# Gated attention in chunks of 128 tokens with decays taken from each chunk's middle, and both directions in one score tile

## The diff under test

The chunks are 128 tokens long instead of 64, so a direction has three carried states instead of seven. The running sum of the log decays is taken over a chunk as before, and then the sum at the chunk's middle is subtracted from it; `gla_qd` and `gla_ki` are the exponentials of the centred sum and of its negative. The state is kept with the decay from one chunk's middle to the next chunk's middle in it, so that `gla_ki` also serves for the chunk products and `gla_ke` is gone. Both directions' scores of a head go into one tile, `gla_att`: ScalarE copies the forward scores, VectorE overwrites them with the backward ones where the mask says so, and one matmul for each token tile then applies both. ScalarE copies the turned keys and scales each new state by its decay, VectorE adds the next product. The outputs stay in PSUM, where ScalarE squares them and VectorE normalises them head by head. The keys and scores of the next head are issued ahead of the outputs of a head. The banks have fixed roles and the waits are by semaphores of their own. Elsewhere the change joins some semaphores into one another (for the subkeys, the final gain and some of the later block's signals), which leaves the order of the work as it was; the mask constant is half as large.

```diff
-GLA_H, GLA_DV, GLA_C = 4, 256, 64
+GLA_H, GLA_DV, GLA_C = 4, 256, 128
+GLA_STEPS = S // GLA_C - 1
+GLA_MID = (GLA_C // 2 - 1, GLA_C // 2)
...
+        KEY_BANK = 2
+        ATT_BANKS = (3, 4)
+        OUT_BANKS = (5, 6)
+        KV_BANKS = (7, 0, 1)
...
+            def turn_keys(h, d):
+                pe.wait_ge(gl_opnd, 2 * h + d + 1)
+                if 2 * h + d:
+                    pe.wait_ge(gl_key_in, 2 * h + d)
+                for i in range(GLA_STEPS):
+                    c = gla_chunk(d, i)
+                    mm = nc.tensor.transpose(PS[KEY_BANK][:, i * P:(i + 1) * P], ki[:, h, d, c * P:(c + 1) * P], ident)
+                mm.then_inc(gl_key, 1)
...
+                        mm = nc.tensor.matmul(PS[ATT_BANKS[d]][:, c], ki[:, h, d, c], qd[:, h, d, c], start=True, stop=True)
+                    mm.then_inc(gl_score, 1)
...
+            def products(h):
+                pe.wait_ge(gl_key_in, 2 * h + 2)
+                if h:
+                    pe.wait_ge(gl_sum, 2 * h)
+                else:
+                    pe.wait_ge(lg_free, 2 * GLA_H)
+                for i in range(GLA_STEPS):
+                    for d in range(2):
+                        mm = nc.tensor.matmul(PS[KV_BANKS[i]][:, d * 256:d * 256 + 256], kiN[:, d, i, :],
+                                              v1[:, gla_chunk(d, i), h * 256:(h + 1) * 256], start=True, stop=True)
+                    mm.then_inc(gl_kv, 1)
+            def out_half(t):
+                return PS[OUT_BANKS[t // 2]][:, (t % 2) * 256:(t % 2) * 256 + 256]
+            def outputs(h):
+                pe.wait_ge(gl_att, h + 1)
+                if h:
+                    pe.wait_ge(gl_norm, h)
+                for t in range(TT):
+                    nc.tensor.matmul(out_half(t), att[:, h % 2, t * P:(t + 1) * P], v1[:, t, h * 256:(h + 1) * 256],
+                                     start=(t % 2 == 0), stop=False)
+                pe.wait_ge(gl_state, GLA_STEPS * (h + 1))
+                for t in range(TT):
+                    before = [(0, t - 1)] if t else []
+                    after = [(1, TT - 2 - t)] if t < TT - 1 else []
+                    for d, i in before + after:
+                        mm = nc.tensor.matmul(out_half(t), qd[:, h, d, t * P:(t + 1) * P], St[:, i, d, :],
+                                              start=False, stop=(t % 2 == 1 and (d, i) == (before + after)[-1]))
+                    if t % 2:
+                        mm.then_inc(gl_out, 1)
+            def ahead(h):
+                turn_keys(h, 0)
+                scores(h)
+                turn_keys(h, 1)
+            ahead(0)
+            products(0)
+            for h in range(GLA_H):
                 if h + 1 < GLA_H:
...
+                    ahead(h + 1)
+                outputs(h)
+                if h + 1 < GLA_H:
+                    products(h + 1)
+            pe.wait_ge(gl_norm, GLA_H - 1)
             pe_transposes(pe, at, v1, ks=range(KD - 2))
...
-                    a.wait_ge(gl_exp, 2 * h)
+                    a.wait_ge(gl_scan, 2 * h)
...
-                    n = 2 * h + d
-                    a.wait_ge(gl_scan, n + 1)
-                    nc.scalar.activation(qd[:, sl, d, :], bb[:, d, :], ACT.Exp, scale=1.0 / 16)
-                    nc.scalar.activation(ki[:, sl, d, :], bb[:, d, :], ACT.Exp, scale=-1.0 / 16)
-                    nc.scalar.activation(dch[:, sl, d, :], bb[:, d, (63, 0)[d]::64], ACT.Exp, scale=1.0 / 16)
-                    a.wait_ge(gl_diff, n + 1)
-                    nc.scalar.activation(ke[:, sl, d, :], ke[:, sl, d, :], ACT.Exp, scale=1.0 / 16).then_inc(gl_exp, 1)
+                    a.wait_ge(gl_scan, 2 * h + d + 1)
+                    nc.scalar.activation(qd[:, h, d, :], la[:, d, :], ACT.Exp, scale=1.0 / 16)
+                    nc.scalar.activation(ki[:, h, d, :], la[:, d, :], ACT.Exp, scale=-1.0 / 16)
+                    nc.scalar.activation(dch[:, h, d, :], dlog[:, h, d, :], ACT.Exp, scale=1.0 / 16).then_inc(gl_exp, 1)
...
+            def key_in(h, d):
+                a.wait_ge(gl_key, 2 * h + d + 1)
+                nc.scalar.activation(kiN[:, d, :, :], PS[KEY_BANK][:, 0:GLA_STEPS * P].rearrange("p (i x) -> p i x", x=P),
+                                     ACT.Copy).then_inc(gl_key_in, 1)
+            def forward_scores(h):
+                a.wait_ge(gl_score, 2 * h + 1)
+                if h >= 2:
+                    a.wait_ge(gl_out, 2 * (h - 1))
+                nc.scalar.activation(att[:, h % 2, :], PS[ATT_BANKS[0]][:, :], ACT.Copy).then_inc(gl_att_fwd, 1)
+            def carry(h, i):
+                if i:
+                    a.wait_ge(gl_sum, (GLA_STEPS - 1) * h + i)
+                else:
+                    a.wait_ge(gl_kv, GLA_STEPS * h + 1)
+                for d in range(2):
+                    j = i if d == 0 else GLA_STEPS - 1 - i
+                    src = Sq[:, i - 1, d, :] if i else PS[KV_BANKS[0]][:, d * 256:d * 256 + 256]
+                    last = nc.scalar.activation(St[:, i, d, :], src, ACT.Copy, scale=dch[:, h, d, j:j + 1])
+                last.then_inc(gl_state, 1)
+            def squares(h):
                 for t in range(TT):
+                    if t % 2 == 0:
+                        a.wait_ge(gl_out, 2 * h + t // 2 + 1)
+                    last = nc.scalar.activation(ki[:, h, t // 2, (t % 2) * 256:(t % 2) * 256 + 256],
+                                                PS[OUT_BANKS[t // 2]][:, (t % 2) * 256:(t % 2) * 256 + 256],
                                                 ACT.Square, accum_out=stat[:, 16 + 4 * h + t:17 + 4 * h + t])
                 last.then_inc(gl_ss, 1)
+            def deviations(h):
+                a.wait_ge(gl_ms, h + 1)
+                nc.scalar.activation(stat[:, 48 + 4 * h:52 + 4 * h], stat[:, 32 + 4 * h:36 + 4 * h], ACT.Sqrt).then_inc(gl_sd, 1)
+            key_in(0, 0)
+            forward_scores(0)
+            key_in(0, 1)
+            for h in range(GLA_H):
+                carry(h, 0)
+                if h:
+                    deviations(h - 1)
+                if h + 1 < GLA_H:
+                    key_in(h + 1, 0)
+                carry(h, 1)
+                if h + 1 < GLA_H:
+                    forward_scores(h + 1)
+                carry(h, 2)
+                if h + 1 < GLA_H:
+                    key_in(h + 1, 1)
+                squares(h)
+            deviations(GLA_H - 1)
...
             def cumulate(h, d):
                 n = 2 * h + d
                 v.wait_ge(gl_soft, n + 1)
-                nc.vector.tensor_scalar(la[:, :], PS[d][:, :], PR(("gla_b_f", "gla_b_b")[d], h), 0.0,
+                if h:
+                    v.wait_ge(gl_exp, n - 1)
+                nc.vector.tensor_scalar(la[:, d, :], PS[d][:, :], PR(("gla_b_f", "gla_b_b")[d], h), 0.0,
                                         ALU.add, ALU.min).then_inc(lg_free, 1)
                 v.wait_ge(lg_free, n + 1)
-                ch.link(nc.vector.tensor_tensor(la[:, :], la[:, :], bb[:, d, :], ALU.subtract))
+                ch.link(nc.vector.tensor_tensor(la[:, d, :], la[:, d, :], bb[:, d, :], ALU.subtract))
                 ways = slice(None) if d == 0 else slice(None, None, -1)
-                nc.vector.tensor_tensor_scan(out=bb[:, d, ways], data0=C("reset64"), data1=la[:, ways],
-                                             initial=0.0, op0=ALU.mult, op1=ALU.add).then_inc(gl_scan, 1)
-                v.wait_ge(gl_scan, n + 1)
-                e = (63, 0)[d]
-                nc.vector.tensor_tensor(c64(ke[:, h, d, :]), c64(bb[:, d, :])[:, :, e:e + 1].broadcast_to([P, 8, 64]),
-                                        c64(bb[:, d, :]), ALU.subtract).then_inc(gl_diff, 1)
+                ch.link(nc.vector.tensor_tensor_scan(out=bb[:, d, ways], data0=C("reset128"), data1=la[:, d, ways],
+                                                     initial=0.0, op0=ALU.mult, op1=ALU.add))
+                b, centred = chunks(bb[:, d, :]), chunks(la[:, d, :])
+                m, e = GLA_MID[d], GLA_END[d]
+                ch.link(nc.vector.tensor_tensor(centred, b, b[:, :, m:m + 1].broadcast_to([P, S // GLA_C, GLA_C]), ALU.subtract))
+                here, onward = (slice(0, GLA_STEPS), slice(1, GLA_STEPS + 1))[::1 if d == 0 else -1]
+                nc.vector.tensor_tensor(dlog[:, h, d, :].unsqueeze(2), centred[:, here, e:e + 1], b[:, onward, m:m + 1],
+                                        ALU.add).then_inc(gl_scan, 1)
             def operands(h, d):
-                sl = h
                 v.wait_ge(gl_exp, 2 * h + d + 1)
-                nc.vector.scalar_tensor_tensor(out=qd[:, sl, d, :], in0=q1[:, h, :], scalar=GLA_SCALE, in1=qd[:, sl, d, :],
+                nc.vector.scalar_tensor_tensor(out=qd[:, h, d, :], in0=q1[:, h, :], scalar=GLA_SCALE, in1=qd[:, h, d, :],
                                                op0=ALU.mult, op1=ALU.mult)
-                nc.vector.tensor_tensor(ki[:, sl, d, :], k1[:, h, :], ki[:, sl, d, :], ALU.mult)
```

(94 more changed lines are left out.)

131 lines of the change are left out of this document (33 added, 98 removed).

## The program it belongs to

```python
GLA_CHUNK = 64

def gla_chunked(q, k, v, log_a, strict):
    # q, k, log_a: [B,H,S,dk] f32 (log_a <= 0); v: [B,H,S,dv] f32
    # o_t = sum_{s<=t (or s<t if strict)} (q_t * prod_{r=s+1..t} a_r) . k_s v_s
    B, H, S, dk = q.shape
    n = S // GLA_CHUNK
    c = lambda t: t.reshape(B, H, n, GLA_CHUNK, t.shape[-1])
    q, k, v, log_a = c(q), c(k), c(v), c(log_a)
    b = jnp.cumsum(log_a, axis=3)
    b_end = b[:, :, :, -1:, :]
    q_dec = q * jnp.exp(b)
    k_inv = k * jnp.exp(-b)
    mask = jnp.tril(jnp.ones((GLA_CHUNK, GLA_CHUNK), dtype=bool), k=-1 if strict else 0)
    att = jnp.where(mask, jnp.einsum('bhncd,bhnsd->bhncs', q_dec, k_inv), 0.0)
    o_intra = jnp.einsum('bhncs,bhnsv->bhncv', att, v)
    kv_chunk = jnp.einsum('bhncd,bhncv->bhndv', k * jnp.exp(b_end - b), v)
    decay_chunk = jnp.exp(b_end[:, :, :, 0, :])
    def step(state, inp):
        d, kv_c = inp
        return d[..., None] * state + kv_c, state
    _, s_prev = lax.scan(step, zeros, (decay_chunk, kv_chunk))
    return o_intra + jnp.einsum('bhncd,bhndv->bhncv', q_dec, s_prev)

def gla_mixer(h, ...):       # h [1, 512, 1024], 4 heads, dk 128, dv 256
    q, k, v, g, r = split(h @ w_in)
    r_f, r_b = jnp.split(r, 2, axis=-1)
    # per direction: log_a = log_sigmoid(r @ w_up + b_up) / 16
    q = heads(q) * 128 ** -0.5
    o_f = gla_chunked(q, k, v, la_f, strict=False)
    o_b = flip(gla_chunked(flip(q), flip(k), flip(v), flip(la_b), strict=True))
    o = rmsnorm(o_f + o_b, norm_w) * jax.nn.silu(g)
    return o.reshape(B, S, GLA_VAL_DIM) @ w_out

def first_block(x, ...):
    for i in range(2):
        h = rmsnorm(x, norm_mix[i])
        x = x + (gla_mixer(h, ...) if i % 2 == 0 else attn_mixer(h, ...))
        x = x + conv_ffn(rmsnorm(x, norm_ffn[i]), ...)
    return x
```

## Baseline

| | before |
|---|---|
| median of 3 runs | 1841.18 us (1834.71 to 1844.62) |
| profiled execution, span of the slowest core | 1788.4 us (its own device time is not in the profile) |
| spans of the eight cores | 1743.0 to 1788.4 us |
| TensorE matmuls busy | 1584.6 us (89%) |
| VectorE busy | 843.0 us (47%) |
| ScalarE busy | 419.3 us (23%) |
| GpSimd busy | 1060.1 us (59%) |
| mean granted TensorE clock of the slowest core | 0.908 |
| chain that ended last: PE, DVE | 70%, 16% of the span |

### Its profile

How to read it: one execution, slowest core, us unless ns; L and a number is a source line. 1 busy time by engine, 2 the same in 40 slices (tenths; PEclk the granted TensorE clock), 3 DMA queues, 4 the chain that set the end, 5 groups by cost and what they waited for, 6 DMA issues and landing times.

```text
span 1788.4 us, 17163 instructions; the slowest of 8 cores (1743.0 to 1788.4 us)
## 1 busy us (share of the span) xinstructions
PE 1584.6 (89%) x6859; PEld 1162.8 (65%) x6859; DVE 843.0 (47%) x1184; ACT 419.3 (23%) x723; POOL 1060.1 (59%) x545
## 2 busy tenths in 40 slices
PE   6999889999999999979999999999999997834455
PEld 5777567888888887845678888888857764410001
DVE  1199652444226622785235651565143431266543
ACT  3255021322002212145222210222042521111100
POOL 5778006567878876880257887888736410156683
PEclk9999998889999999988889999999999999966555
DMA  5232002222333332210025333333324247889997
GB/s 166 83 95 82 12 3 85 68 83 82 100 101 95 95 96 81 83 36 12 25 83 163 95 95 95 100 100 95 94 83 120 71 155 245 285 273 312 321 324 246
DMA packets 60287, 216.37 MB, mean 121 GB/s; under 512 B 7120, under 2 KB 8016, under 8 KB 59952
## 3 DMA queue, kind: packets, MB, share of 16 engines
q1 hardware_dynamic: 38880, 141.58, 25.7%
q0 software_dynamic: 18432, 67.12, 11.6%
q10 hardware_dynamic: 2896, 6.59, 1.2%
HBM read 214.86 MB, written 0.26 MB: 120 GB/s over the span
## 4 chain that ended last, share of the span: by engine, by line
PE 70%; DVE 16%; DMA 4%; POOL 3%; issue 3%; ACT 2%; another core or an unknown queue 1%; DVEq 0%; POOLq 0%
PE bank L357 33%; PE bank L398 23%; PE bank L994 2%; PE bank L1254 1%; PE bank L1101 1%; DMA XN<-in_peer_u,ro_experts 1%; DVE gla_b L800 1%; DVE gla_state L872 1%; DVE gla_ke L804 1%; DMA X<-in_peer_u,ro_experts 1%; DMA expert_rows_b<-in_peer_v,ro_experts 1%; PE bank L696 1%; POOL expert_rows_a L1950 1%; POOL expert_rows_b L1950 1%; DVE gla_la L798 1%
## 5 line engine op out<-in xcount | busy, mean ns | idle before, releaser
L2005 POOL TENSOR_TENSOR w_hi<-w_raw,zero 128x1024 fp32r<-128x1024 f32 x202 | 391.2, 1937 | 500.5 <-PE bank L398 304.7
L2007 POOL TENSOR_TENSOR w_lo<-w_raw,w_hi 128x1024 fp32r<-128x1024 f32 x202 | 507.1, 2510 | 15.9
L357 PE MATMUL bank<-hT_hi,w_hi 128*128 128x512 f32 x848 | 337.2, 398 | 2.1 <-DVE hT_lo L466 2.1
L357 PE MATMUL bank<-hT_lo,w_hi 128*128 128x512 f32 x848 | 336.3, 397 | 0.0
L357 PE MATMUL bank<-hT_hi,w_lo 128*128 128x512 f32 x848 | 336.3, 397 | 0.0
L357 PEld LDWEIGHTS bank<-hT_hi,w_hi 128*128 128x128 f32 x848 | 163.7, 193 | 38.2 <-issue 3.9
L357 PEld LDWEIGHTS bank<-hT_hi,w_lo 128*128 128x128 f32 x848 | 163.7, 193 | 33.9
L357 PEld LDWEIGHTS bank<-hT_lo,w_hi 128*128 128x128 f32 x848 | 163.7, 193 | 33.7 <-issue 0.2
L398 PE MATMUL bank<-w_hi,hT_hi 128*128 128x512 f32 x416 | 169.5, 407 | 4.7 <-ACT gla_v L757 3.3
L398 PE MATMUL bank<-w_hi,hT_lo 128*128 128x512 f32 x416 | 168.2, 404 | 0.0
L398 PE MATMUL bank<-w_lo,hT_hi 128*128 128x512 f32 x416 | 168.1, 404 | 0.0
(11 more groups left out here) (386 smaller groups left out, 2078.3 us busy)
## 6 DMA issues: line engine op xcount, KB each, us to landing
w_raw<-in_weights SPq DMA_DIRECT2D x202, 512.0 KB, 3.5
tail_ring<-in_tail_weights SPq DMA_DIRECT2D x38, 512.0 KB, 8.8
w_raw<-in_tail_weights SPq DMA_DIRECT2D x15, 512.0 KB, 7.0
w_spent<-in_tail_weights SPq DMA_DIRECT2D x15, 512.0 KB, 9.3
X<-in_x ACTq DMA_DIRECT2D x4, 512.0 KB, 9.9
mem<-in_mem ACTq DMA_DIRECT2D x1, 1024.0 KB, 6.3
ro_subkeys<-in_subkeys ACTq DMA_DIRECT2D x1, 1024.0 KB, 10.3
cst<-in_consts ACTq DMA_DIRECT2D x1, 712.0 KB, 11.4
```

The lines of the kernel that those rows point to most:

```text
L357: mm = nc.tensor.matmul(bank[:, 0:n], w[:, s, k * P:(k + 1) * P], h[:, k, 0:n], start=(k == 0 and i == 0), stop=(k == KD - 1 and i == 2))
L2005: nc.gpsimd.tensor_tensor(w_hi[:, s, :], w_raw[:, s, :], zeros, ALU.add).then_inc(w_hi_done, 1)
L2007: nc.gpsimd.tensor_tensor(w_lo[:, s, :], w_raw[:, s, :], w_hi[:, s, :].bitcast(F32), ALU.subtract).then_inc(w_split, 1)
```

## A guess before measuring

TensorE was to bound the head loop except in the last head: 34 + 8 + 3 + 8 = 53 us for 75.7, 23 us gained, plus 1 us from an earlier start, 24 us in all: 1817 us, range 1806 to 1829.

## Timing with the edit

New time over old: 0.9855, so faster.

The changed kernel takes 1814.72 us (median of 4 runs, 1807.3 to 1837.14), the kernel before beside it 1837.95 us (median of 4, 1830.85 to 1844.62). The ratio is 0.9855 with a 95% interval of 0.9809 to 0.9902: faster, by 23 us in the medians and by 18 to 35 us by the interval.

A forecast was written before the change was run, and what follows sets the result against it.

The forecast's parts named there:

- TensorE bounds the head loop: Attention head loop: TensorE sets its time, except in the last head, for which 3 us are allowed.
- 53 us for the attention: Attention stretch, 181.3 to 257.0 us before: 53 us in place of 75.7, a gain of 23 us.
- the next heads' keys and scores: Attention head loop: scores and key turns of three heads, issued inside the loop, add an estimated 8 us.
- what lies open in the last head: End of the head loop: the state chain and the normalisation of the head before lie open, allowed 3 us.
- the tail: End of the attention, from the last output at about 248.9 us to 257.0: stays near 8 us.
- With that order the states are made behind TensorE's work: Head loop: a head's states are made while TensorE works on the next head's keys and scores; 3 us allowed for the last.
- The loop starts perhaps 1 us sooner: Before the attention: VectorE loses the 13.2 us `gla_ke` multiply, but projections end little earlier; perhaps 1 us won.
- The clock as the way to the other side: Whole kernel: mean clock falls from 0.908 to 0.885, busy TensorE grows about 40 us, total 1857 us; slower given 0.02.

The follow-up runs named there:

- second profile: The changed kernel once more, no edit, on another chip: decays stage 114.5 us, attention 47.3 us, fastest run 1732.49 us; no interval for the ratio.

## Afterwards

### Why the prediction was right in its total and not in its terms

The forecast was 1817 us, 24 us under the kernel before, as 23 us won in the attention and 1 us ahead of it. The kernel took 1814.72 us, 23 us less, ratio 0.9855 (0.9809 to 0.9902). The total came out because two errors had opposite signs: near full clock the attention won 27.8 us and not 23, and the stage ahead of it lost 8.8 us and did not win 1, which leaves 19.0 us. That the measured difference lies within 1 us of the forecast is luck besides, as the interval allows 18 to 35 us.

**The main cause.** The time was won in the attention, and most of it by chunk length. With chunks of 128 tokens as the only change to the old kernel, the attention fell from 75.1 to 54.8 us, 20.3 us, and the fastest run from 1749.85 to 1729.83 us. With 64-token chunks a head cost 17.06 us. In it the chain of waits ran for 5.9 us through a serial row of state updates on VectorE:

```profile
200.03 1.13 PE bank L677 x8
201.16 0.02 issue
201.19 0.44 DVE gla_state L870
...
206.44 0.49 DVE gla_state L872
206.93 0.14 issue
207.07 1.97 PE bank L687 x8
```

With 128 tokens there are three states a direction instead of seven, they fit behind TensorE's own products, and a head costs 11.3 us. TensorE itself was idle for only 2.1 us of the 17.06, as it made the rest of the products and turned the next head's keys beside the row. The other 3.7 us of the gain are its own work, which fell from 15.0 to 11.3 us a head as 20 full matmuls took the place of 36 mostly half-height ones. Chunk length does both at once; neither was tried by itself.

**"TensorE bounds the head loop"** was right. With every score application issued twice the attention grew by 6.8 us for 16 matmuls, the full price of each (0.42 us).

**"53 us for the attention"** was too long. It measured 50.3 us at a clock of 0.85 and, in a second profile, 47.3 us at 0.93, so the gain there was 25 to 28 us and not 23. The term of the sum that was off is the price of a matmul of 256 columns: 0.53 us, read from the old loop, against 0.43 us in a dense row (six in 2.59 us). Over 64 matmuls that is 6 us. The clock is not the reason. Two such matmuls took 1.06 us in the old loop, between half-height ones, and 0.86 us at the same place of the old kernel with chunks of 128 tokens, with the clock at 1.00 in both heads. The forecast summed 34 us for the matmuls, 8 for the next heads' keys and scores, 3 for what lies open in the last head and 8 for the tail. In the second profile these measured 27.6, 7.4, 2.6 (waits and restarts in two heads) and 7.1 us, together 44.7. The other 2.6 us are a term that the sum lacked: the first six products took 5.15 us, at a clock of 0.55, where later ones took 2.59; in the 6.9 us before them TensorE had been busy for 3.0 us. From 54.8 us with chunk length alone to 47.3 us with the whole change, 6.8 us are the shared score tile. The rest, 0.7 us, was not taken apart.

**"With that order the states are made behind TensorE's work"** was right but no gain over the old kernel. With each head's outputs put ahead of the next head's keys and scores again, and all else of the change kept, the attention took 55.1 us, 7.8 us more. The old kernel with longer chunks, though, already kept its chain on TensorE with its own order in the first three heads, and its attention took 54.8 us. The new arrangement needs its order; it does not win by it.

**"The loop starts perhaps 1 us sooner"** failed in sign. The stage from the first gate logits to the first chunk product grew from 105.7 us to 110.1 us in the first profile (clock 0.88) and to 114.5 us in a second one, on another chip (clock 0.95). The step saw only what VectorE loses there, the 13.2 us of the third operand's multiply, and left out what it gets: an add of three columns for each head and direction, taken for nothing. The eight adds took 15.3 us, as each stands beside GpSimd's weight split and ends when that ends (2.24 us; 0.16 us for the one that met no split). That alone would be about even: VectorE was busy for 95.2 us of the stage in the second profile and for 96.9 us before. But the adds stand between the running sum and ScalarE's exponentials, and ScalarE evicts the projection's banks only behind those: in the second profile TensorE waited 5.8 us once and 3.0 us once for evictions, where before it had waited 3.3 us once. Without the add the stage took 100.5 us; with the decays taken from the chunk's edge, so that neither the centring nor the add is there, it took 99.8 us, with TensorE's projections back to back. So taking the decays from the chunk's middle makes the stage 9 to 12 us longer than in the old kernel and 14 us or more longer than it need be. In the first profile the loss was smaller, 4.5 us: six of the eight adds lay on the chain that ended last, for 11.2 us, and for 24.7 us it ran through one row of TensorE's projections, which takes 22.0 us at a clock of 1.00. What the add cost at that clock was not tried.

**The clock as the way to the other side**, a denser attention that draws the low clock earlier and longer, did not show. The changed kernel's first profile had a mean clock of 0.864 to 0.876 against 0.904 to 0.930 before, but its clock was already 0.95 in the first 60 us, in work that the change does not touch, where before it was 1.00; that is a difference between executions. The 143 us behind the attention were granted 0.82 on six cores and 1.00 on two in the profile before, 0.88 to 0.91 in the first profile of the changed kernel, and 0.99 or 1.00 on all eight cores in its second, behind the same dense attention. On the chips of the later runs the fastest run of the changed kernel lay 17.2 us under that of before, where its two stages were 19.0 us shorter. So little was given back later, 1.8 us by these figures.

The balance at a clock near full: 27.8 us won in the attention (20.3 by chunk length, 6.8 by the shared tile, 0.7 by the rest), 8.8 us lost in the stage of the decays, 19.0 us net. In the first profile, at a lower clock, it is 24.8 won and 4.5 lost.

### What to carry to other kernels

When a serial row of small updates stands between two matmul groups, count its steps first: fewer and larger steps, in the row and in the matmuls, won 20 of the 28 us here. One score tile in place of two won 7 more, and the new order hardly any by itself. Price a new small operation by the engine beside it and by the chain it enters, not by its columns: three columns on VectorE, between a scan and the exponentials that gate TensorE's banks, cost 14 us in eight pieces, though VectorE was busy for only 3.4 us more. And take the price of a matmul from a stretch where it runs densely among its like, if the forecast says that it will.

### What the runs showed of the hardware

- An operation of VectorE on two SBUF operands that starts while GpSimd's elementwise operation runs first waits for what that one has left, at both sizes seen. The 128x3 add took 2.24 us against 0.16 us without a neighbour. The 128x512 centring took 2.20 us from 88.16 us on, beside a split that ended at 89.81, against 0.69 us where none ran when it began. The 128x512 operation that reads its large operand from PSUM (`L843`) did not wait: it took 0.75 us from 82.30 us on, beside a split that ran from 82.35 to 84.24, and 0.74 us elsewhere.
- The stage of the decays was longer at the higher clock (114.5 us at 0.95, 110.1 us at 0.88). In the first profile one of the eight adds met a gap of GpSimd's, in the second none did; whether that is the whole of the difference was not tried.
